# VectorE takes the first tile's low part ahead of the second tile's norm, in the front of a streaming encoder step

## Chip, cores and metric

The kernel is one program for one core of a Trainium2 chip. The metric is its device time in microseconds (us): the median over several runs of the unchanged program. Next to it stands one profiled execution, from which all single durations come. The engines are TensorE (PE in the profile; its weight loads are PEld), VectorE (DVE), ScalarE (ACT), GpSimd (POOL) and SyncE (SP), whose queue issues most DMAs. Each engine runs its own list of instructions in order; they meet only at semaphores.

## What is computed

One layer of a transformer-like trunk for 1024 prompt tokens and 8 x 16 sample tokens (1152 tokens, 9 tiles of 128), width 1024. What matters here is the first step of the layer:

```python
def layer(x, c, k_past, v_past, logf_past, conv_buf, h0, p):
    mod = jax.nn.silu(c) @ p['w_mod'] + p['b_mod']
    sh1, sc1, g1, sh2, sc2, g2 = jnp.split(mod, 6, axis=-1)
    h = modulate(rms_norm(x, p['norm1']), sh1, sc1)          # h * (1 + scale) + shift
    q, k, v, fl, xb, gb = jnp.split(h @ p['w_in'], SPLITS, axis=-1)
    ...                                                        # attention, recurrence, gates, output projection
    h2 = modulate(rms_norm(x, p['norm2']), sh2, sc2)
    x = x + g2[:, None, :] * hier_moe(h2, p)                   # 32 experts, top 2
```

Everything is float32. The outputs are the final norm of x, and the keys, values, log forget values and recurrent states.

## The kernel before

The program has several blocks; the change lies in the first, called the front here. It computes the modulation from c, norms and transposes the nine token tiles, and multiplies h by the value weights.

**Products in three parts.** A float32 number is split into a high part in the faster fp32r format and a low part, x - high. A product is hi*lo + lo*hi + hi*hi; `product3` (lines 441 to 449) issues three matmuls for each of the 8 chunks of 128 rows, in the order of lines 446, 447, 448. ScalarE makes the high parts by a copy (`put_h`, L592; `split_v`, L596) and VectorE or GpSimd the low parts by a subtraction (`lo_of`, whose instructions all carry L439).

**The front's stages.** TensorE computes the modulation rows (L781) and spreads them over partitions (L788, semaphores `bc_p` and `bc_s`). VectorE makes A1 = (1 + scale) * norm weight (L705 for the prompt, L714 for the samples) and ScalarE copies the shift, B1 (L608, L610). Then for each token tile t:

- ScalarE, `rms_tile(t)`: sum of squares and root (L586, L588);
- VectorE, `norm_tile(t)`: reciprocal (L679), multiplication by the reciprocal and A1 (L681), addition of B1 (L685), which raises `xn_made`. SyncE's load of tile t+2 waits for it (L467);
- TensorE, `turn_tile(t)`: waits for `xn_made` and makes 8 transposes (L798) into two PSUM banks, then raises `xn_T`;
- ScalarE, `put_h(t)`: the high part of the transposed tile (L592), raises `h_hi`;
- VectorE, `put_h(t)`: the low part (L439, h_lo from PSUM and h_hi), raises `h_lo`;
- TensorE, `v_product(t)`: 24 matmuls of 512 columns for half of the values, after `h_lo` has t+1.

**The value weights.** Their first half (n = 0) comes in four quarters k = 0 to 3, two chunks each. ScalarE makes the four high parts (`wv_hi` counts them); GpSimd makes the low parts of quarters 0 and 1, VectorE those of 2 and 3 with `split_v(0, 2)` and `split_v(0, 3)`. Product 0 meets quarter 2 at its 13th matmul and quarter 3 at its 19th. Only the first product waits for the weights' low parts.

**The orders written out by hand.** ScalarE: rms of tiles 0 and 1, quarter 0, B1 for the prompt and the samples, quarters 1 to 3, `put_h(0)`, `put_h(1)`, rms of tiles 2 and 3, and then a loop over the tiles. VectorE's order around the change is printed below (lines 702 to 726): after A1 it norms both first tiles, takes the low part of tile 0, quarters 2 and 3, the low part of tile 1, A1 for the samples and the norm of tile 2, and then enters its loop. TensorE:

```python
turn_tile(0)
turn_tile(1)
for t in range(NT):
    v_product(t)
    if t + 2 < NT:
        turn_tile(t + 2)
```

`turn_tile(2)` and later ones also wait for `h_lo` to have t-1. At the end of the front all engines meet at a barrier (`clear_semaphores`), and the next block starts.

Of the kernel before, what the change touches and what calls it, by code (L numbers as in the profile page):

```python
# [62 lines left out]
def trunk(nc, a, o):  # L63

    (y_p, y_s, k_p, v_p, lf_p, cv_p, h_p, k_s, v_s, lf_s, cv_s, h_s) = o
    with ExitStack() as ctx:
        sems = {}

        def sem(name):
            if name not in sems:  # L70
                sems[name] = nc.alloc_semaphore(name=name)
            return sems[name]
# [81 lines left out]
        def banks(b, n, parts=P):  # L154

            return PS[0:parts, b:b + n, :].rearrange("p b n -> p (b n)")
# [233 lines left out]
        raw_at = (("region1", R1, 0), ("region1", R1, 1), ("region1", R1, 2), ("region1", R1, 3), ("region3", R3, 0), ("region3", R3, 1))  # L390
        hi_at = (("region2", 0), ("region2", 1), ("region2", 2), ("region2", 3), ("region3", 2), ("region3", 3))
        ew = [view(R, UNIT * k, 4, 512) for _, R, k in raw_at]
        ewl = [part(f"ew_lo{u}", n, UNIT * k, 4, 512) for u, (n, _, k) in enumerate(raw_at)]
        ewh = [part(f"ew_hi{u}", n, UNIT * k, 4, 512) for u, (n, k) in enumerate(hi_at)]
        xg = [view(WR, D * j, D) for j in range(2)]
# [41 lines left out]
        def lo_of(eng, lo, x, hi):  # L437

            return eng.tensor_tensor(lo, x, hi.bitcast(F32), ALU.subtract)  # L439
# [18 lines left out]
        with nc.Block() as block:  # L458
# [208 lines left out]
            def _(e):  # L667
# [8 lines left out]
                def norm_tile(t):  # L676
                    j, k = t % 2, t // PT_
                    e.wait_ge(sem("rms"), t + 1)
                    nc.vector.reciprocal(rst[:, j:j + 1], rms[:, j:j + 1]).then_inc(sem("rst"), 1)  # L679
                    e.wait_ge(sem("rst"), t + 1)  # L680
                    stt(out=xn[j], in0=xt[j], scalar=rst[:, j:j + 1], in1=A1[k], op0=ALU.mult, op1=ALU.mult).then_inc(sem("xn_scaled"), 1)  # L681
                    if t == 0 or t == PT_:
                        e.wait_ge(sem("b1"), k + 1)
                    e.wait_ge(sem("xn_scaled"), t + 1)
                    tt(xn[j], xn[j], B1[k], ALU.add).then_inc(sem("xn_made"), 1)  # L685

                def put_h(t):
                    cols = slice(t * P, (t + 1) * P)
                    e.wait_ge(sem("h_hi"), t + 1)
                    lo_of(nc.vector, hTl[:, :, cols], banks(4 + 2 * (t % 2), 2).rearrange("p (c n) -> p c n", c=CH), hTh[:, :, cols]).then_inc(sem("h_lo"), 1)  # L690

                def split_v(n, k):
                    e.wait_ge(sem("wv_hi"), n * 4 + k + 1)
                    lo_of(nc.vector, wvl[n][:, 2 * k:2 * k + 2, :], wv[n][:, 2 * k:2 * k + 2, :], wvh[n][:, 2 * k:2 * k + 2, :]).then_inc(sem("wv_loD"), 1)
# [10 lines left out]
                stt(out=A1[0], in0=banks(6, 2), scalar=1.0, in1=N1, op0=ALU.add, op1=ALU.mult).then_inc(sem("a1"), 1)  # L705
                e.wait_ge(sem("a1"), 1)
                norm_tile(0)
                norm_tile(1)
                put_h(0)
                split_v(0, 2)  # L710
                split_v(0, 3)
                put_h(1)
                e.wait_ge(sem("bc_s"), 1)
# [240 lines left out]
        def mod_in(u):  # L954

            return (f"modv_w{u % 2}", u // 2 * 16 + 16) if u < 14 else (f"modv_w{u - 12}", 16)
        mod_done = {u1 - 1: n for n, (_, u1, _, _) in enumerate(MOD_SETS)}

        with nc.Block() as block:
# [2011 lines left out]
```

## Time and profile before

| | us |
|---|---|
| median of 3 runs | 2131.43 |
| lowest, highest run | 2130.34, 2134.16 |
| the profiled execution | 2129.92 |
| its span, first to last instruction | 2128.0 |
| TensorE busy | 2023.9 (95%) |
| VectorE busy | 1327.8 (62%) |
| ScalarE busy | 1070.3 (50%) |
| mean granted TensorE clock | 0.987 |

In a timeline row stand the start in us from the start of the span, the duration in us, engine, line, operation, the tiles out<-in, shapes and types, the number of instructions merged, and in brackets how long the engine sat idle before and what ended the idle time. A row of merged instructions reaches from the first one's start to the last one's end. Successive instructions of one engine overlap by about 0.1 us in the rows; a matmul's start-to-start distance is its real cost in a stream, its own duration is longer.

### The profile page before, as it was taken

How to read it: one execution, taken by the hardware profiler on the slowest of the kernel's cores; microseconds unless marked ns; L12 is line 12 of the kernel's file. 1: busy time of each engine (PE TensorE's matmuls, PEld its weight loads, DVE VectorE, ACT ScalarE, POOL GpSimd, SP SyncE). 2: the span in 40 equal slices, each digit the busy share in tenths (PEclk: the TensorE clock that was granted, in tenths of full speed). 3: DMA queues.
4: the chain of work that ended last, by engine and by line, in shares of the span. 5: the costliest groups of instructions: out<-in, count | busy, mean ns of one | idle time of the engine just before them, and what ended most of it. 6: DMA issues, size and time to landing. Idle time of an engine off the chain costs nothing. (4 is left out here: it accounts for less than half of the span.)

```text
span 2128.0 us, 30516 instructions
## 1 busy us (share of the span) xinstructions
PE 2023.9 (95%) x11897; PEld 1736.2 (82%) x11897; DVE 1327.8 (62%) x1778; ACT 1070.3 (50%) x1402; POOL 379.3 (18%) x282
## 2 busy tenths in 40 slices
PE   5999999999988999999999999999999999999996
PEld 2888888877755999989999999787788888888872
DVE  3623666665564355664453444477799888888985
ACT  3422444443445355664343333222677877777874
POOL 2001011111000222230110001232122222212215
PEclk9999999999999999999999999999999999999998
DMA  7323222243469111135454486335899999999987
GB/s 259 102 69 103 62 62 61 63 142 109 144 209 268 43 43 32 42 95 154 140 165 139 140 238 183 129 109 187 308 361 379 376 383 388 388 381 381 391 310 278
DMA packets 252020, 415.95 MB, mean 195 GB/s; under 512 B 23943, under 2 KB 192647, under 8 KB 226162
## 3 DMA queue, kind: packets, MB, share of 16 engines
q1 hardware_dynamic: 238018, 381.37, 52.0%
q0 software_dynamic: 10944, 24.01, 3.0%
q10 hardware_dynamic: 2928, 8.77, 1.2%
q8 instruction: 91, 1.49, 0.3%
q14 instruction: 39, 0.32, 0.0%
HBM read 382.65 MB, written 45.66 MB: 201 GB/s over the span
## 5 line engine op out<-in xcount | busy, mean ns | idle before, releaser
L439 DVE TENSOR_TENSOR ew_lo<-region,ew_hi 128x2048 fp32r<-128x2048 f32 x192 | 432.7, 2286 | 23.3 <-ACT ew_hi L2334 22.2
L2334 ACT ACTIVATE ew_hi<-region 128x2048 fp32r<-128x2048 f32 x192 | 367.8, 1919 | 117.2 <-DMA region<-in_w 115.3
L439 DVE TENSOR_TENSOR wm_lo<-weights,wm_hi 128x1024 fp32r<-128x1024 f32 x91 | 124.2, 1367 | 142.7 <-ACT wm_hi L1429 142.0
L2863 PE MATMUL PS<-ew_lo,xT_hi 128*128 128x512 f32 x512 | 202.9, 396 | 8.3 <-issue 7.2
L2865 PE MATMUL PS<-ew_hi,xT_hi 128*128 128x512 f32 x512 | 200.4, 391 | 0.0
L2864 PE MATMUL PS<-ew_hi,xT_lo 128*128 128x512 f32 x512 | 199.8, 390 | 0.0
L1429 ACT ACTIVATE wm_hi<-weights 128x1024 fp32r<-128x1024 f32 x92 | 97.2, 1057 | 129.6 <-DMA weights<-in_w_pa 69.9
L1284 ACT ACTIVATE region<-region,small 128x896 f32<-128x896 f32 (+7 forms) x128 | 98.4, 770 | 82.2 <-DVE small L1584 82.1
L446 PE MATMUL PS<-h_lo,wx_hi 128*128 128x384 f32 x384 | 132.5, 345 | 1.0 <-POOL wx_lo L439 1.0
L1584 DVE CUSTOM_DVE_ANT_0 region<-PS,region 128x896 f32<-128x896 f32 (+7 forms) x128 | 92.3, 755 | 60.8 <-PE PS L1855 60.2
L446 PE MATMUL PS<-h_lo,wm_hi 128*128 128x384 f32 x384 | 129.0, 336 | 0.0
L448 PE MATMUL PS<-h_hi,wx_hi 128*128 128x384 f32 x384 | 128.4, 334 | 0.0
L448 PE MATMUL PS<-h_hi,wm_hi 128*128 128x384 f32 x384 | 128.4, 334 | 0.0
L447 PE MATMUL PS<-h_hi,wx_lo 128*128 128x384 f32 x384 | 128.3, 334 | 0.0
L2231 POOL DMA_INDIRECT y_d<-weights,slots x32 | 76.1, 2378 | 270.7 <-ACT weights L2363 265.1
L447 PE MATMUL PS<-h_hi,wm_lo 128*128 128x384 f32 x368 | 122.9, 334 | 0.0
L2863 PEld LDWEIGHTS PS<-ew_lo,xT_hi 128*128 128x128 f32 x512 | 96.6, 189 | 29.9 <-issue 9.6
L2865 PEld LDWEIGHTS PS<-ew_hi,xT_hi 128*128 128x128 f32 x512 | 96.4, 188 | 20.6
L2864 PEld LDWEIGHTS PS<-ew_hi,xT_lo 128*128 128x128 f32 x512 | 96.6, 189 | 19.1
L2226 POOL DMA_INDIRECT weights<-h_d,slots x32 | 63.1, 1971 | 204.6 <-PE PS L2853 183.7
L2896 PE MATMUL PS<-ew_lo,hhT_hi 128*128 128x512 f32 x248 | 99.3, 401 | 0.0
L2898 PE MATMUL PS<-ew_hi,hhT_hi 128*128 128x512 f32 x248 | 97.0, 391 | 0.0
(449 smaller groups left out, 4850.0 us busy)
## 6 DMA issues: line engine op xcount, KB each, us to landing
region<-in_w SPq DMA_DIRECT2D x192, 1024.0 KB, 7.9
weights<-in_w_gate SPq DMA_DIRECT2D x46, 512.0 KB, 3.9
region<-in_w_mod SPq DMA_DIRECT2D x19, 1024.0 KB, 5.7
weights<-in_w_in SPq DMA_DIRECT2D x36, 512.0 KB, 3.9
weights<-in_w_pb SPq DMA_DIRECT2D x24, 512.0 KB, 5.1
weights<-in_w_pa SPq DMA_DIRECT2D x24, 512.0 KB, 3.7
region<-F_d SPq DMA_DIRECT2D x16, 512.0 KB, 6.8
region<-y_d SPq DMA_DIRECT2D x16, 512.0 KB, 10.2
```

Source lines behind the costliest of these rows:

```text
L439: return eng.tensor_tensor(lo, x, hi.bitcast(F32), ALU.subtract)
L446: mm(out, lh(c), rl(c), start=c == 0, stop=False)
L447: mm(out, ll(c), rh(c), start=False, stop=False)
L448: last = mm(out, lh(c), rh(c), start=False, stop=c == CH - 1)
L1284: act(row, row, ACT.Exp, scale=-1.0, bias=mn[:, u:u + 1], accum_out=ls[:, u:u + 1]).then_inc(sem(f"exp{hh}"), 1)
L1429: act(wmh[mix_slot[k]], wm[mix_slot[k]], ACT.Copy).then_inc(sem(f"wm_hi{mix_slot[k]}"), 1)
L2334: act(ewh[w], ew[w], ACT.Copy).then_inc(sem(f"eu_hi{w}"), 1)
L2863: mm(out, lh(c), ewl[w][:, c, :], start=first and c == 0, stop=False)
L2864: mm(out, ll(c), ewh[w][:, c, :], start=False, stop=False)
L2865: last = mm(out, lh(c), ewh[w][:, c, :], start=False, stop=end and c == 3)
L2896: mm(out, hi[:, c, :], ewl[w][:, q, :], start=c == 0, stop=False)
L2898: last = mm(out, hi[:, c, :], ewh[w][:, q, :], start=False, stop=c == 3)
```

## The change

VectorE's list in the front is put into another order; no instruction is added, removed or altered, and no other engine's list changes. The low part of quarter 2 and the low part of tile 0 now stand between the norms of tile 0 and tile 1. Before, they stood behind both norms, the low part of tile 0 first.

```diff
@@ -705,9 +705,9 @@
                 stt(out=A1[0], in0=banks(6, 2), scalar=1.0, in1=N1, op0=ALU.add, op1=ALU.mult).then_inc(sem("a1"), 1)
                 e.wait_ge(sem("a1"), 1)
                 norm_tile(0)
+                split_v(0, 2)
+                put_h(0)
                 norm_tile(1)
-                put_h(0)
-                split_v(0, 2)
                 split_v(0, 3)
                 put_h(1)
                 e.wait_ge(sem("bc_s"), 1)
```

## Rows read from the trace of the kernel before

**Rows 1.** The page: span and busy time of each engine.

```profile
span 2128.0 us, 30516 instructions
PE 2023.9 (95%) x11897; PEld 1736.2 (82%) x11897; DVE 1327.8 (62%) x1778; ACT 1070.3 (50%) x1402; POOL 379.3 (18%) x282
```

**Rows 2.** Windows: us, busy PE, PEld, DVE, ACT, POOL, granted clock, DMA share, GB/s.

```profile
0.00:50.00 50.00, 25.68 (x118) 9.53 (x119) 17.15 (x17) 16.95 (x23) 10.95 (x24) 0.90 0.77 276
50.00:100.00 50.00, 49.81 (x248) 41.53 (x248) 30.99 (x34) 21.33 (x32) 3.08 (x2) 1.00 0.29 95
100.00:150.00 50.00, 50.00 (x256) 43.06 (x255) 13.69 (x16) 12.66 (x17) 1.68 (x1) 1.00 0.19 56
```

**Rows 3.** Timeline of TensorE, 39 to 60 us.

```profile
39.78 1.09 PE L798 MATMUL PS<-ident,region 128*128 128x128 f32 x8 [2.54 <-DVE region L685]
44.35 1.97 PE L798 MATMUL PS<-ident,region 128*128 128x128 f32 x8 [3.47 <-DVE region L685]
45.97 0.78 PE L446 MATMUL PS<-wv_lo,h_hi 128*128 128x512 f32 x1
46.54 0.63 PE L447 MATMUL PS<-wv_hi,h_lo 128*128 128x512 f32 x1
46.97 0.63 PE L448 MATMUL PS<-wv_hi,h_hi 128*128 128x512 f32 x1
...
51.86 0.39 PE L447 MATMUL PS<-wv_hi,h_lo 128*128 128x512 f32 x1
52.09 0.39 PE L448 MATMUL PS<-wv_hi,h_hi 128*128 128x512 f32 x1
52.67 1.09 PE L798 MATMUL PS<-ident,region 128*128 128x128 f32 x8 [0.19 <-DVE region L685]
...
59.08 1.04 PE L798 MATMUL PS<-ident,region 128*128 128x128 f32 x8
```

**Rows 4.** Timeline of VectorE, 38 to 53 us.

```profile
38.50 1.22 DVE L685 TENSOR_TENSOR region<-region 128x1024 f32<-128x1024 f32 x1
39.65 0.16 DVE L679 RECIPROCAL small<-small 128x1 f32<-128x1 f32 x1
39.84 3.19 DVE L681 SCALAR_TENSOR_TENSOR region<-region,small 128x1024 f32<-128x1024 f32 x1
43.06 1.22 DVE L685 TENSOR_TENSOR region<-region 128x1024 f32<-128x1024 f32 x1
44.21 1.22 DVE L439 TENSOR_TENSOR h_lo<-PS,h_hi 128x1024 fp32r<-128x1024 f32 x1
45.34 2.35 DVE L439 TENSOR_TENSOR wv_lo<-weights,wv_hi 128x1024 fp32r<-128x1024 f32 x2
47.61 1.22 DVE L439 TENSOR_TENSOR h_lo<-PS,h_hi 128x1024 fp32r<-128x1024 f32 x1
48.74 1.22 DVE L714 SCALAR_TENSOR_TENSOR region<-PS,region 128x1024 f32<-128x1024 f32 x1
49.88 0.15 DVE L679 RECIPROCAL small<-small 128x1 f32<-128x1 f32 x1
50.06 1.29 DVE L681 SCALAR_TENSOR_TENSOR region<-region,small 128x1024 f32<-128x1024 f32 x1
51.39 1.23 DVE L685 TENSOR_TENSOR region<-region 128x1024 f32<-128x1024 f32 x1
```

**Rows 5.** Timeline of ScalarE, 38 to 50 us.

```profile
38.20 2.95 ACT L596 ACTIVATE wv_hi<-weights 128x1024 fp32r<-128x1024 f32 x3
41.05 1.02 ACT L592 ACTIVATE h_hi<-PS 128x1024 fp32r<-128x1024 f32 x1
46.35 1.02 ACT L592 ACTIVATE h_hi<-PS 128x1024 fp32r<-128x1024 f32 x1 [4.29 <-PE PS L798]
48.64 1.04 ACT L586 ACTIVATE region<-region 128x1024 f32<-128x1024 f32 x1
```

**Rows 6.** Timelines of GpSimd, of VectorE and of the SyncE queue, single rows.

```profile
39.33 2.62 POOL L439 TENSOR_TENSOR wv_lo<-weights,wv_hi 128x1024 fp32r<-128x1024 f32 x1 [2.75 <-ACT wv_hi L596]
99.28 2.40 POOL L439 TENSOR_TENSOR wv_lo<-region,wv_hi 128x1024 fp32r<-128x1024 f32 x1
99.52 3.24 DVE L439 TENSOR_TENSOR wv_lo<-region,wv_hi 128x1024 fp32r<-128x1024 f32 x1 [1.48 <-ACT wv_hi L596]
44.32 0.34 SPq L467 DMA_DIRECT2D region<-in_x_prompt  x1
```

**Rows 7.** Windows of 2 us, columns as in rows 2.

```profile
42.00:44.00 2.00, 0.00 (x0) 0.00 (x0) 1.97 (x2) 0.06 (x1) 0.00 (x0) 0.50 0.62 137
44.00:46.00 2.00, 1.65 (x9) 1.66 (x9) 2.00 (x3) 0.00 (x0) 0.00 (x0) 0.50 0.37 80
46.00:48.00 2.00, 2.00 (x7) 1.62 (x6) 2.00 (x3) 1.65 (x2) 0.00 (x0) 0.57 0.85 221
48.00:50.00 2.00, 2.00 (x10) 1.68 (x9) 2.00 (x3) 1.94 (x6) 0.00 (x0) 1.00 0.31 31
```

## What I predict, and from what

> **What bounds the kernel now.** The page comes first: TensorE is busy for 95% of the span, VectorE for 62% [rows 1]. The windows of 50 us then show where the rest is: TensorE works 25.68 of the first 50 us, and 49.81 and 50.00 in the next two [rows 2]. So the front's head, up to about 52 us, is a chain of waits, and what follows is a TensorE stream that starts when the head lets it and is only moved by what happens there.
>
> The third view is TensorE's timeline in that head [rows 3]. It turns tile 0 at 39.78, sits idle for 3.47 us until VectorE's addition L685, turns tile 1 at 44.35, and goes straight into product 0 at 45.97. Between 44.35 and 45.97 lie the 8 transposes at half clock (8 of them take 1.97 us, against 1.09 at the full clock), so product 0 follows the transposes without a gap. Its other input, the low part of tile 0, was ready at 44.21 + 1.22 = 45.43, which is 0.54 us before the product [rows 3, 4]. **What ends last is the norm of tile 1**: it ends at 43.06 + 1.22 = 44.28, and TensorE starts 0.07 later. The low part of tile 0 has slack, and TensorE's order puts `turn_tile(1)` ahead of product 0. The change takes up the part with slack and puts back the part without.
>
> The fourth view, VectorE's rows, tells why that norm is late [rows 4]. Its multiplication L681 takes 3.19 us at 39.84 and 1.29 us at 50.06, so 1.90 us are a stall. GpSimd's low part of quarter 1 runs from 39.33 to 41.95 [rows 6], and 41.95 + 1.08 = 43.03 is the end of that multiplication: it seems to begin when GpSimd ends.
>
> **The change, step by step.** Up to the end of norm 0 (38.50 + 1.22 = 39.72) nothing differs. Then, with times on the axis of the profiled execution:
>
> 1. *`split_v(0, 2)`* needs the third high part. ScalarE's three take 2.95 us from 38.20, so I put the second one's end (the third of the four quarters) near 38.20 + 2.95 x 2/3 = 40.2 [rows 5]. It could begin there, in the middle of GpSimd's subtraction. The nearest row for what happens then is the same instruction at 99.52: started 0.24 us behind a GpSimd subtraction it took 3.24 us and ended at 102.76, 1.08 after GpSimd's 99.28 + 2.40 = 101.68; unhindered, two of them take 2.35 us [rows 4, 6]. So I end it at 41.95 + 1.08 = 43.03, where the multiplication ended before. The bound below is no stall: 40.2 + 1.22 = 41.4. The stall is not removed, it is handed from one instruction to another.
>
> The Trainium skill says the same ("SBUF — State Buffer", "Who interferes with whom"): a VectorE instruction with two inputs in SBUF contends with a GpSimd instruction that reads SBUF, and whichever starts first keeps the shared ports for its whole length. By that rule the wait that the change fills isn't free for this instruction, though it would be for one with an input in PSUM. The two stalled rows agree with it (each ended 1.08 us behind GpSimd). If the rule didn't hold here, the result would be the first rival's below.
>
> 2. *`put_h(0)`* needs ScalarE's high part, ready at 41.05 + 1.02 = 42.07 [rows 5], so it isn't kept waiting. Successive independent instructions start 1.13 us apart (44.21 to 45.34 [rows 4]): it starts at 42.95 and ends at 44.17, which is 1.26 us earlier than before. Nobody uses that: TensorE is still in front of `turn_tile(1)`.
>
> 3. *`norm_tile(1)`* then runs from about 44.08. Norm 2, unhindered, takes 51.39 + 1.23 - 49.88 = 2.74 us [rows 4]. It ends at 46.8 instead of 44.28: **+2.5 us** at TensorE's transposes. The same from the other side: the path gets `put_h(0)` (+1.13) and an unhindered reciprocal and multiplication (0.16 + 1.28, about +1.4, the old one's slot being taken by the quarter).
>
> 4. *Behind it.* SyncE's load of tile 3 (44.32 [rows 6]) waits for the same semaphore, and so do the loads queued behind it on SP; all are 2.5 us later. Before, the tile was there when ScalarE squared it at 48.64, 4.32 us after the issue [rows 5, 6]; that square also moves by 2.5, since ScalarE's `put_h(1)` waits for the transposes, so the distance stays. The load of tile 2 is not moved. `split_v(0, 3)` ends near 47.9 and product 0 reaches its 19th matmul only after 50 us: cost nothing. VectorE then idles until `h_hi` of tile 1 (46.35 + 1.02 + 2.5 = 49.9), and its low part, A1 for the samples and norm 2 follow as before: norm 2 ends at 49.9 + (52.62 - 47.61) = 54.9, against 52.62.
>
> 5. *What is given back.* Before, product 0's last matmul started at 52.09 and the next slot, 0.23 us later, was 52.32, while `turn_tile(2)` started at 52.67: 0.35 us of waiting for norm 2. Now the slot is 52.32 + 2.5 = 54.8, and norm 2 with the same 0.05 us of signalling gives 54.95 to 55.0. So `turn_tile(2)` moves by 2.3 rather than 2.5 us. From there on TensorE streams: the next transposes, at 59.08, had no wait before them [rows 3], and the next 50 us are full [rows 2].
>
> 6. *The clock.* The granted clock is 0.50 from 42 us and reaches 1.00 near 47.7, 3.3 us after the transposes of tile 1 began; TensorE had worked without a pause since then [rows 3, 7]. I take the same 3.3 us of slow stretch behind the later start. Matmuls start 0.43 us apart at half clock (46.54 to 46.97) and 0.23 at full. A rise that comes up to 1.7 us later or earlier costs or gives at most 0.8 us. No row shows what a pause of 6.0 instead of 3.5 us does, but the clock was already at its low level in the shorter one, so a longer one can't lower it.
>
> **The sum:** 2.53 - 0.22 = 2.3 us. Later stages hang on TensorE's stream and on a barrier, so I let the shift through whole; if a later stage had slack for it, the end would be 0. The profiled execution, 2129.92 us (2.0 above its span, 1.5 below the median), becomes 2132.2, and the median 2131.43 becomes **2133.8 us**, +0.11%. A measurement of this kernel tells about 0.2% (4.3 us) from no change, so this is "the same", on the slow side.
>
> **Rivals.**
>
> *A: the quarter isn't held up.* It ends at 41.4, `put_h(0)` starts with `h_hi` at 42.1 and ends at 43.3, norm 1 runs from 43.2 to 46.0: +1.7 at the transposes, at most 0.2 given back, 2133.0 us. Against it stand both stalled rows. Chance 0.06.
>
> *B: slower by over 0.2%, the clock stays low.* Place: product 0. TensorE now pauses from 40.87 to 46.9, 6.0 us, before it starts. If the clock were not raised until product 0 is through, its 24 matmuls would take 24 x 0.43 = 10.3 us instead of 52.32 - 45.97 = 6.35, +4.0 on top of 2.3: 2137.7 us. It decides from about 4.3 - 2.3 = 2.0 us, that is 10 more matmuls at half rate (0.20 us each): a rise 4 us later than the 3.3 us of before. For it: the clock rises only some time after work begins. Against it: TensorE has no reason to pause once it has started. With whatever else hurts later stages, chance 0.10.
>
> *C: it is faster, by the order.* If product 0 waited for the low part of tile 0 last, its 1.26 us would be gained: 2130.2 us. Against it: the 0.54 us of slack and the order of TensorE's list. A faster result of over 0.2% has no mechanism I can see. Chance 0.03.
>
> *D: no effect at the end.* A later stage, held by something else than TensorE's stream, absorbs the shift: 2131.4. The full windows speak against it in the first 150 us. Chance 0.09.
>
> **Numbers.** Forecast 0.72, A 0.06, B 0.10, C 0.03, D 0.09. Range 2130.5 to 2137.0 us: the forecast with the clock's 0.8 us and the scatter of the runs (2130.3 to 2134.2), A and D, and the lower part of B's run-up. Faster by over 0.2%: 0.03; within: 0.87; slower: 0.10.
>
> **What would show it.** In the changed kernel's trace: the quarter's subtraction behind norm 0 takes about 2.8 us and ends 1.08 us behind GpSimd's; h_lo of tile 0 ends near 44.2 with nobody starting on it; norm 1 takes 2.7 us and ends near 46.8; TensorE is idle 6.0 us before the transposes of tile 1; product 0 starts near 48.5 and `turn_tile(2)` near 55.0. The prediction is wrong if TensorE starts the transposes of tile 1 before 46, if the clock is still low at 52 us, or if the 2.3 us are there at 60 us and missing at the end.

## The result and the profile after

| | median, us | runs | ratio to before, 95% interval |
|---|---|---|---|
| before | 2128.96 | 11 | |
| changed | 2140.91 (2128.68 to 2146.65) | 11 | 1.0032 [1.0019, 1.0046] |

The changed kernel is slower by 0.32%, 6.8 us by the ratio, where I had forecast 0.11%. Its median lies above my range (2130.5 to 2137.0), and so does 1.0032 times the 2131.43 us that I started from (2138.3). The quotient of the two medians is larger still, 1.0056 (12.0 us). Here and below I go by the ratio, which comes with an interval. The profiled execution of the changed kernel is the slowest of its 11 runs (2146.65 us). It has a span of 2144.8 us, 16.8 us more than the one of before. Two traces can show 16.8 us of difference and hold several causes. So the first question is how much of it is the change's, and the experiments below are mostly about that.

First the place of the change. The timeline of VectorE, of GpSimd and of TensorE in the changed kernel (columns as in the rows of before):

```profile
39.57 1.23 DVE L685 TENSOR_TENSOR region<-region 128x1024 f32<-128x1024 f32 x1
41.30 2.80 DVE L439 TENSOR_TENSOR wv_lo<-weights,wv_hi 128x1024 fp32r<-128x1024 f32 x1 [0.50 <-ACT wv_hi L596]
44.02 1.21 DVE L439 TENSOR_TENSOR h_lo<-PS,h_hi 128x1024 fp32r<-128x1024 f32 x1
45.16 0.15 DVE L679 RECIPROCAL small<-small 128x1 f32<-128x1 f32 x1
45.34 1.29 DVE L681 SCALAR_TENSOR_TENSOR region<-region,small 128x1024 f32<-128x1024 f32 x1
46.66 1.23 DVE L685 TENSOR_TENSOR region<-region 128x1024 f32<-128x1024 f32 x1
...
40.40 2.62 POOL L439 TENSOR_TENSOR wv_lo<-weights,wv_hi 128x1024 fp32r<-128x1024 f32 x1 [3.92 <-ACT wv_hi L596]
```

```profile
40.85 1.97 PE L798 MATMUL PS<-ident,region 128*128 128x128 f32 x8 [2.56 <-DVE region L685]
47.94 1.97 PE L798 MATMUL PS<-ident,region 128*128 128x128 f32 x8 [5.12 <-DVE region L685]
49.56 0.78 PE L446 MATMUL PS<-wv_lo,h_hi 128*128 128x512 f32 x1
...
56.66 1.04 PE L798 MATMUL PS<-ident,region 128*128 128x128 f32 x8
```

Everything in this execution is 1.08 us later already at the end of norm 0 (40.80 against 39.72), before the change has acted. Times in the front are therefore best counted from the end of norm 0. From there the transposes of tile 1 start at 7.14 us, against 4.62 in [rows 3, 4]: +2.52. The quarter's subtraction takes 2.80 us and ends at 44.10, 1.08 behind GpSimd's end at 43.02. The low part of tile 0 is ready at 45.23, and nothing starts on it until 49.56. The 3.47 us of idle time ahead of the transposes of tile 1 [rows 3] have become 5.12.

The windows of 50 us, in which the third number from the right is the granted clock, show where the rest of the 16.8 us is. Of the changed kernel:

```profile
50.00:100.00 50.00, 50.00 (x244) 41.70 (x244) 32.19 (x34) 21.76 (x35) 0.00 (x0) 0.97 0.27 82
200.00:250.00 50.00, 49.40 (x346) 40.40 (x347) 28.97 (x71) 20.95 (x44) 3.39 (x4) 0.94 0.10 30
700.00:750.00 50.00, 48.39 (x285) 44.62 (x284) 10.36 (x12) 11.53 (x21) 12.85 (x14) 0.88 0.17 45
```

and of the kernel before, the last two:

```profile
200.00:250.00 50.00, 49.62 (x385) 42.28 (x386) 33.12 (x86) 23.19 (x55) 5.34 (x4) 1.00 0.10 29
...
700.00:750.00 50.00, 49.35 (x275) 47.45 (x274) 19.42 (x19) 20.12 (x27) 9.78 (x8) 1.00 0.13 34
```

In the changed kernel the clock is at its low level, 1.2 GHz, in parts of two later stretches in which the trace of before has 2.4 GHz throughout. The low stretch near 200 us costs 2.9 us against the trace of before; the third trace of the kernel before, below, has it too and loses 2.8 us there. The second one lies in the stage of short matmuls for the samples' attention and looks so. Windows of 5 us, the changed kernel and then the kernel before:

```profile
690.00:695.00 5.00, 3.88 (x24) 1.61 (x24) 2.20 (x11) 1.44 (x5) 0.00 (x0) 0.61 0.77 214
695.00:700.00 5.00, 4.50 (x55) 2.43 (x53) 1.31 (x7) 1.37 (x4) 0.00 (x0) 0.50 0.16 47
700.00:705.00 5.00, 4.33 (x53) 2.00 (x51) 0.00 (x0) 3.03 (x5) 1.61 (x1) 0.50 0.00 0
705.00:710.00 5.00, 4.06 (x16) 3.67 (x14) 0.29 (x1) 0.65 (x2) 3.78 (x7) 0.50 0.35 105
```

```profile
670.00:680.00 10.00, 8.62 (x99) 6.20 (x103) 5.00 (x15) 3.88 (x10) 0.87 (x3) 0.83 1.00 279
680.00:685.00 5.00, 4.50 (x81) 2.32 (x76) 2.60 (x12) 2.74 (x10) 0.00 (x0) 1.00 0.74 244
685.00:690.00 5.00, 3.83 (x69) 2.06 (x59) 2.24 (x9) 2.62 (x9) 0.00 (x0) 1.00 0.41 102
```

Matching the same matmul in both traces, the changed kernel is 8.4 us behind at 573.5 us of the trace of before, 5.3 us at 678.9 us (the trace of before has a short dip of its own in between) and 14.0 us at 696.6 us, when the next stage streams. So 8.8 us are lost here, 5.6 net of the earlier dip, some 640 us behind the change and in code that is the same. Of the 8.8, 6.3 fall behind the first matmul of the low stretch, where the changed kernel is 7.7 us behind. The stretch lasts 20.5 us and ends 14.5 us behind, so it costs some 7 us. The rest is lost ahead of it, 0.9 of it in one wait for VectorE. By the same matching only 3.9 us of the 16.8 are there at 60 us, and 1.08 of these were there before the change acted.

### The profile page after: what moved, and what is told of

Same layout as the page of the kernel before. It is cut to its first block and busy times, and to the rows that moved or that the text cites. A ratio compares the mean times of both kernels' runs of the same rounds, so it can differ in the third digit from the quotient of the medians.

```text
span 2144.8 us, 30516 instructions
## 1 busy us (share of the span) xinstructions
PE 2039.7 (95%) x11897; PEld 1746.0 (81%) x11897; DVE 1326.0 (62%) x1778; ACT 1069.3 (50%) x1402; POOL 371.3 (17%) x282
## 5 line engine op out<-in xcount | busy, mean ns | idle before, releaser
L2865 PEld LDWEIGHTS PS<-ew_hi,xT_hi 128*128 128x128 f32 x512 | 96.1, 188 | 20.5
L2231 POOL DMA_INDIRECT y_d<-weights,slots x32 | 65.5, 2046 | 262.8 <-ACT weights L2363 257.3
## 6 DMA issues: line engine op xcount, KB each, us to landing
region<-y_d SPq DMA_DIRECT2D x16, 512.0 KB, 10.2
```

What stands on the lines that cost most here:

```text
L2865: last = mm(out, lh(c), ewh[w][:, c, :], start=False, stop=end and c == 3)
```

## The experiments

Two theories stood at the start. **Shift**: the order moves TensorE's stream by about 2.5 us, the end moves by as much, and the rest of the two traces' distance is chance. **Later**: a late front makes later stages slower, so that 2.5 us become 7 or more. A third, **clock**, said that the longer pause keeps TensorE's clock low in the front.

All ratios are to runs of the kernel before on the same chip, with their 95% interval. "t1" and "t2" are the starts of the transposes of tile 1 and tile 2, in us behind the end of norm 0, each read from the profiled execution: the row of L798 (L800 or L802 where lines are added) less the end of the first row of L685 (L687) behind A1. They are taken before rounding and can differ by 0.01 from what the rows give (4.62 in the trace of before). The first two cuts of code are against the kernel before, the next two against the changed kernel, the last two against the kernel before again.

**The kernel before against itself** (before_again, before_third; no edit).

> The kernel before, unchanged, timed against itself. It measures what two sets of runs of one program differ by. All theories: a ratio of 1.000. If it is off by over 0.001, the ratio of 1.0032 of the changed kernel is partly scatter. Its trace should show the transposes of tile 1 4.6 us behind the end of norm 0 (44.35 - 39.72 before).

> The kernel before against itself again: 1.000. The trace: transposes of tile 1 at 4.6 us behind the end of norm 0. If the low clock between 680 and 710 us is chance and not the change's doing, it is as likely to be found here as in the changed kernel (3.4 us or none in two traces of the kernel before so far, 20.5 us in both of the changed one).

Measured: 1.0009 [0.9995, 1.0023] and 1.0011 [0.9995, 1.0027]. Both intervals hold 1, and both lie to the same side by as much as I had forecast for the change. The 35 runs of the kernel before beside the first went from 2124.9 to 2143.1 us, 18 us apart. The three runs that I had before the prediction were 3.8 us apart. t1 was 4.61 and 4.61, t2 13.92 and 13.01 (12.94 in the trace of before): even in one program t2 differs by 1 us, which the clock does during product 0. Neither trace had a low clock between 680 and 710 us.

**The changed kernel again** (after_again, after_third, after_fourth; no edit).

> The changed kernel again. Theory 'shift' (the new order moves product 0 by about 2.5 us and later stages take over what they get, the rest of the 16.7 us between the two traces being chance): ratio 1.0010 to 1.0015, median near 2132, and a trace in which the distance to the kernel before is near 3 us at 200 us and at 1400 us. Theory 'clock' (the longer pause keeps the clock low behind it): up to 2 us more in the front, ratio to 1.002. Theory 'later' (the shift of the front makes a later stage slower): ratio 1.003 to 1.006, and again some 6 us lost between 660 and 710 us.

> The changed kernel a third time. Its first two ratios were 1.0032 [1.0019, 1.0046] and 1.0011 [0.9994, 1.0029]; the dose gave 10.1 us more in the front and 1.0064. Theory 'shift': 1.0010 to 1.0015 in the mean of this and the next. Theory 'more than the shift' (some 4 us on top that the first ratio holds and the second does not): 1.003. The trace: transposes of tile 1 near 7.1 us and turn_tile(2) near 15.3 to 15.9 us behind the end of norm 0.

> The same program as after_third, for a second set of runs: same expectation. What the two differ by is what the runs can't tell from nothing.

Measured: 1.0011 [0.9994, 1.0029], 1.0017 [1.0001, 1.0033] and 1.0012 [0.9999, 1.0025]. t1 was 7.14, 7.15 and 7.13; t2 15.26, 15.69 and 16.05. The time between 680 and 710 us settles the largest piece of the first trace: after_again had the low clock again,

```profile
685.00:690.00 5.00, 3.69 (x26) 1.47 (x30) 2.41 (x12) 1.26 (x4) 0.00 (x0) 0.53 0.80 213
690.00:695.00 5.00, 4.50 (x54) 2.37 (x53) 1.11 (x4) 1.37 (x4) 0.00 (x0) 0.50 0.09 27
695.00:700.00 5.00, 4.10 (x52) 2.00 (x51) 0.00 (x0) 3.18 (x6) 1.86 (x1) 0.50 0.00 0
```

but after_third, the same program, had the full clock there,

```profile
690.00:695.00 5.00, 3.62 (x60) 1.82 (x56) 2.53 (x12) 1.98 (x7) 0.00 (x0) 1.00 0.77 224
695.00:700.00 5.00, 3.82 (x80) 2.17 (x72) 1.07 (x4) 2.90 (x9) 0.00 (x0) 1.00 0.21 52
700.00:705.00 5.00, 3.14 (x30) 2.60 (x24) 0.29 (x1) 1.59 (x4) 4.81 (x3) 1.00 0.35 105
```

So the long low stretch is not a property that the changed order always has. Two kernels further below have it as well: quarter_only for 20.5 us, and pool_later, whose front is ahead of the kernel before, for 10.2 us. A row of each, quarter_only first:

```profile
690.00:695.00 5.00, 3.83 (x46) 1.95 (x39) 0.82 (x3) 1.28 (x5) 0.00 (x0) 0.50 0.05 14
...
695.00:700.00 5.00, 4.31 (x13) 3.94 (x14) 0.29 (x1) 0.47 (x2) 3.51 (x7) 0.50 0.35 105
```

Of the eight traces of all experiments with a later front than before, three have a stretch of over 10 us there; of the six others one has. Whether a later front makes it more frequent, these numbers can't tell. The granted clock averaged over whole runs shows no sign of it: 0.9826 in the 36 repeats of the changed kernel, 0.9830 in the 24 of the kernel before.

**Half of the change: the quarter alone** (quarter_only).

```diff
                 norm_tile(0)
+                split_v(0, 2)
                 norm_tile(1)
                 put_h(0)
-                split_v(0, 2)
                 split_v(0, 3)
```

> Only the low part of quarter 2 stands between the two norms; the low part of tile 0 is back behind norm 1. Stall handed on: the quarter takes about 2.8 us, norm 1 no longer stalls, and the transposes of tile 1 start 6.0 us behind the end of norm 0 (4.6 before, 7.1 in the changed kernel). Theory 'shift': +1.4 us, ratio 1.0006. Theory 'later': as the changed kernel, 1.003 or more, although the shift is smaller.

Measured: t1 6.01, t2 14.13, ratio 1.0017 [1.0002, 1.0032]. VectorE's timeline shows the stall handed on, 2.80 us for the quarter and 1.28 for the multiplication:

```profile
40.96 2.80 DVE L439 TENSOR_TENSOR wv_lo<-weights,wv_hi 128x1024 fp32r<-128x1024 f32 x1 [0.51 <-ACT wv_hi L596]
43.68 0.15 DVE L679 RECIPROCAL small<-small 128x1 f32<-128x1 f32 x1
43.86 1.28 DVE L681 SCALAR_TENSOR_TENSOR region<-region,small 128x1024 f32<-128x1024 f32 x1
```

The place is as forecast; the time decides nothing, since its interval holds 1.0006 and 1.003. The profiled execution has the long low stretch at 684 to 705 us.

**The other half: the low part of tile 0 alone** (low_part_only).

```diff
                 norm_tile(0)
-                norm_tile(1)
                 put_h(0)
+                norm_tile(1)
                 split_v(0, 2)
```

> Only the low part of tile 0 stands between the two norms; quarter 2 is back behind them. It waits for ScalarE's high part, 2.4 to 3.1 us behind the end of norm 0 depending on the clock during the first transposes; then the transposes of tile 1 start 6.3 to 7.0 us behind the end of norm 0, though VectorE has 1.2 us less work ahead of norm 1 than in the changed kernel: GpSimd is through by then, so nothing stalls. Theory 'shift': +1.6 to +2.4 us, ratio 1.0008 to 1.0012. Theory 'later': 1.003 or more.

Measured: t1 6.96, t2 15.08, ratio 1.0005 [0.9989, 1.0021]. This half waits for ScalarE instead of GpSimd and costs nearly as much as both together (t1 7.14):

```profile
38.43 1.22 DVE L685 TENSOR_TENSOR region<-region 128x1024 f32<-128x1024 f32 x1
42.69 1.22 DVE L439 TENSOR_TENSOR h_lo<-PS,h_hi 128x1024 fp32r<-128x1024 f32 x1 [3.03 <-ACT h_hi L592]
...
38.47 3.40 POOL L439 TENSOR_TENSOR wv_lo<-weights,wv_hi 128x1024 fp32r<-128x1024 f32 x1 [2.01 <-ACT wv_hi L596]
```

The two costs don't add: the quarter alone gave t1 +1.39, the low part alone +2.34, both +2.52. In this trace the quarter is nearly free beside the low part, because the transposes of tile 0 ran slowly (1.88 us) and `h_hi` came late. Where they run at the full clock it isn't: in after_third (1.09 us) ScalarE's high part ended 2.33 us behind norm 0, and the low part started only at 3.23, behind the quarter. There the low part would have come some 0.9 us sooner without the quarter; that is worked out from the rows, not run.

**A dose** (after_plus8).

```diff
                 split_v(0, 2)
+                e.wait_ge(sem("h_hi"), 1)
+                for _k in range(8):
+                    lo_of(nc.vector, ...the operands of put_h(0)...).then_inc(sem("dose"), 1)
+                    e.wait_ge(sem("dose"), _k + 1)
                 put_h(0)
                 norm_tile(1)
```

> The changed kernel with a known dose: the subtraction of tile 0's low part stands 9 times in place of once, each waiting for the one before, ahead of norm 1 (the 8 added ones make the same numbers again). At 1.2 to 1.3 us each that is 9.6 to 10.5 us more at the transposes of tile 1. Theory 'shift' (the end moves by what the transposes of tile 1 move): with the 2.3 us of the changed kernel 12 to 13 us, ratio 1.0055 to 1.0062. Theory 'absorbed' (later stages take up part of a late front): well below, 1.003 or less. Theory 'later' (a late front makes later stages slower): 1.008 or more.

Measured: 1.0064 [1.0043, 1.0085], 13.7 us. t1 was 17.21, which is 12.6 more than before:

```profile
42.62 11.28 DVE L439 TENSOR_TENSOR h_lo<-PS,h_hi 128x1024 fp32r<-128x1024 f32 x9
...
56.59 1.97 PE L802 MATMUL PS<-ident,region 128*128 128x128 f32 x8 [16.06 <-DVE region L685]
```

12.6 us are 1.0059, inside the interval, which reaches from 9.2 to 18.1 us. "Absorbed" (1.003 or less) is out. "Later" as I had put it, 1.008 or more, is at the interval's edge (1.0085), and its factor of two or three on the whole shift (25 us or more, 1.012) is out. A fixed loss of some 4 us on top of the shift (1.0079) is not ruled out by this run. The end moves by what the front moves, from 3.4 us less to 5.5 us more.

**The pause filled** (after_filled).

```diff
+                e.wait_ge(sem("b1"), 2)
+                e.wait_ge(sem("wv_hi"), 1)
+                for _k in range(3):
+                    mm(PS[:, 0, :], wvh[0][:, 0, 0:P], wvh[0][:, 0, :], start=True, stop=True)
                 turn_tile(0)
+                for _k in range(11):
+                    mm(PS[:, 0, :], wvh[0][:, 0, 0:P], wvh[0][:, 0, :], start=True, stop=True)
                 turn_tile(1)
```

> The changed kernel with 3 matmuls of 512 columns ahead of the transposes of tile 0 and 11 in TensorE's pause behind them; their result is overwritten and nothing waits for them. They keep TensorE at work for 2.5 us (full clock) to 4.7 us (half) of the pause of 5 to 6 us. If the low clock behind the pause costs much, as theory 'clock' has it, the transposes of tile 1 and product 0 run faster: product 0 in 5.5 instead of 6.1 to 6.9 us. I expect norm 2 to be the next late thing then, so that turn_tile(2) comes at most 0.9 us sooner: ratio 1.0005 to 1.0012 by theory 'shift'. By theory 'clock' 1.000.

Measured: 1.0028 [1.0012, 1.0043]; t1 7.15, t2 15.19.

```profile
41.54 4.11 PE L821 MATMUL PS<-wv_hi 128*128 128x512 f32 x11
47.53 1.72 PE L798 MATMUL PS<-ident,region 128*128 128x128 f32 x8 [1.88 <-DVE region L685]
48.91 0.78 PE L446 MATMUL PS<-wv_lo,h_hi 128*128 128x512 f32 x1
...
55.57 1.04 PE L798 MATMUL PS<-ident,region 128*128 128x128 f32 x8
```

With the pause cut from 5 to 1.88 us the transposes still ran slow, and t2 gained 0.1 to 0.9 us against the four traces of the changed kernel (15.26 to 16.05). The clock rose during the added matmuls and was low again right behind the short pause:

```profile
44.00:46.00 2.00, 1.65 (x7) 0.99 (x5) 1.97 (x3) 0.00 (x0) 0.00 (x0) 0.89 0.02 2
46.00:48.00 2.00, 0.47 (x4) 0.47 (x5) 1.97 (x3) 0.00 (x0) 0.00 (x0) 0.96 0.00 0
48.00:50.00 2.00, 2.00 (x9) 1.81 (x8) 0.61 (x1) 0.71 (x1) 0.00 (x0) 0.50 0.71 201
```

So product 0 took 6.66 us and not the 5.5 that I had expected at best. "Clock" forecast 1.000 and is out. The stronger evidence against it is product 0 itself, from its first matmul to its last slot: 6.35, 7.68 and 6.77 us in the three traces of the kernel before, 7.10, 6.46, 6.92 and 7.29 in the four of the changed one, 6.9 in the mean of either. In these traces the longer pause cost nothing by the clock in the front. The ratio is higher than "shift" gives (1.0012 at most) and its interval only touches that; what made these runs slower I don't know.

**The stall taken away** (pool_later). VectorE's order is that of before; GpSimd's quarter 1 also waits for norm 1.

```diff
                 for n in range(2):
                     for k in range(2):
                         e.wait_ge(sem("wv_hi"), n * 4 + k + 1)
+                        if n == 0 and k == 1:
+                            e.wait_ge(sem("xn_made"), 2)
                         lo_of(e, ...)
```

> The kernel before, VectorE's order untouched, but GpSimd's subtraction of quarter 1 also waits for the end of norm 1. If the two instructions stall each other, norm 1's multiplication takes 1.3 in place of 3.2 us and the transposes of tile 1 start 2.7 us behind the end of norm 0 (4.6 before). The stall goes to quarter 2 on VectorE: it ends some 6.1 us behind norm 0, and by that norm 2 gets later against product 0, so turn_tile(2) comes only 0.6 us sooner than before. Ratio 0.9995 to 0.9999. If the stall had another cause, 4.6 stays and so does the time.

Measured: t1 2.71, t2 12.35, ratio 0.9998 [0.9982, 1.0014].

```profile
40.45 1.28 DVE L683 SCALAR_TENSOR_TENSOR region<-region,small 128x1024 f32<-128x1024 f32 x1
41.77 1.23 DVE L687 TENSOR_TENSOR region<-region 128x1024 f32<-128x1024 f32 x1
...
43.05 1.97 PE L800 MATMUL PS<-ident,region 128*128 128x128 f32 x8 [0.68 <-DVE region L687]
52.70 1.09 PE L800 MATMUL PS<-ident,region 128*128 128x128 f32 x8 [1.70 <-DVE region L687]
```

The multiplication takes 1.28 in place of 3.19 us [rows 4] and t1 falls by 1.9 us. That shows the stall's cause, which was only inferred before. Part of the stall turns up behind it: the two quarters' subtractions on VectorE, beside GpSimd's now, take 3.13 us in place of 2.35. At t2 0.6 of it is left: TensorE now waits 1.70 us for norm 2, the next late thing.

**A version that takes both away** (norm_sooner, norm_sooner_again): GpSimd as above, and

```diff
                 norm_tile(0)
                 norm_tile(1)
                 put_h(0)
                 split_v(0, 2)
-                split_v(0, 3)
                 put_h(1)
-                e.wait_ge(sem("bc_s"), 1)
-                stt(out=A1[1], ...)
+                split_v(0, 3)
                 norm_tile(2)
+                e.wait_ge(sem("bc_s"), 1)
+                stt(out=A1[1], ...)
```

> As pool_later, and VectorE's order behind norm 1 is: low part of tile 0, quarter 2, low part of tile 1, quarter 3, norm 2, and only then A1 for the samples. What pool_later leaves late, norm 2, ends about 11 us behind norm 0 in place of 12.9: turn_tile(2) comes 1.9 us sooner than in the kernel before. Ratio 0.999, under what the runs can tell from none; the trace decides.

> norm_sooner again. First 0.9989 [0.9974, 1.0005] with 2.1 us less in the front than the kernel before. Theory 'shift': 0.9990. If it is chance, 1.000.

Measured: 0.9989 [0.9974, 1.0005] and 0.9991 [0.9975, 1.0007]; t1 2.71 and 2.71, t2 11.34 and 11.34.

```profile
42.52 1.97 PE L800 MATMUL PS<-ident,region 128*128 128x128 f32 x8 [1.13 <-DVE region L687]
...
51.15 1.03 PE L800 MATMUL PS<-ident,region 128*128 128x128 f32 x8
```

By t2 TensorE's stream is 1.6 to 2.6 us ahead of the three traces of the kernel before and 3.9 to 4.7 ahead of the changed one. Both ratios are on the side of faster by the forecast 0.1%, and neither interval leaves 1 out: better than both kernels in the trace, not shown to be faster than the kernel before in time.

## Why the prediction was right or wrong

**Right: what bounds the front.** TensorE's stream hangs on the norm of tile 1 and not on the low part of tile 0. The low part was ready 4.3 us before anyone used it.

**Right: the handed-on stall and the shift of t1** (steps 1 to 3). 2.53 us were forecast, 2.52 measured, in four traces of the changed kernel 2.51 to 2.54. The quarter ended 1.08 us behind GpSimd's subtraction, as in both stalled rows of before. That agrees with the rule of the Trainium skill ("SBUF — State Buffer", "Who interferes with whom") by which two such instructions exclude each other, and pool_later showed the mechanism. Rival A is out, and so is C: nobody started on the earlier low part.

**Nearly right: t2** (steps 5 and 6). I forecast 2.3 us; the first pair of traces gives 15.87 - 12.94 = 2.9. The mean of the four changed traces, 15.72, less the mean of the three of before, 13.29, is 2.4. The clock's 0.8 us either way was about the size: in the changed trace norm 2 ended at 15.21 and TensorE was still in product 0. That the longer pause can't lower the clock further was right for the front, though for a less tidy reason than I gave: in the first changed trace even the transposes of tile 0 ran at half clock (1.97 us against 1.09 in [rows 3]), so the state of the clock there varies from run to run. My 6.0 us of idle time were 5.12 for the same reason, and 6.00 in after_third, where those transposes took 1.09 us.

**Right: the rest of the kernel lets the shift through.** The dose says so, and rival D is out as the main effect. Rival B, which had product 0 wholly at half clock, is out: the clock rose within it in every trace. The first ratio fell where B had put its number, over 0.2%, but without B's mechanism.

**Wrong: the scatter, and so the range and part of the chances.** I took the scatter from the three runs shown (2130.3 to 2134.2) and gave the clock 0.8 us in all. The term that I left out is the clock in later stages, where TensorE has short matmuls with small gaps. The low level there comes or doesn't come in the same program, and it cost some 7 of the 8.8 us that the first changed trace lost between 679 and 697 us (on the axis of before). The range had to be wider by several us on the slow side, and the chance of a measured slowdown of over 0.2% larger than 0.10; the mean clock of 0.987 over the whole span was a hint that I didn't price. The 0.11% agrees with the repeats all the same (0.08 to 0.19% below), since low stretches come in runs of both kernels.

**What the change costs, then.** Four ratios of the changed kernel are 1.0032, 1.0011, 1.0017 and 1.0012. Weighted by their intervals they give 1.0019, 4 us, and 1.0013 without the first. The kernel before against itself gave 1.0010 in the mean of two. On the chip where both ran, the changed kernel's runs had means of 2136.8, 2137.3 and 2135.8 us, and the repeats of the kernel before 2134.7 and 2134.9: 1.8 us. Against the 35 and 35 other runs of the kernel before there (2133.8 and 2134.0) it is 2.7 us. The traces of the front say 2.4 us. So 2 to 4 us slower, 0.1 to 0.2%, is what the runs support; the first ratio's 6.8 us were not met again. Whether a part of it beyond the shift is real, perhaps through how often the clock falls later, stays open.

## What to carry to other kernels

When work is moved into a wait on one engine, ask of the next engine which of its inputs comes last and in which order it takes them. Here the part that was brought forward had slack, and the part that paid for it had none. A wait in an engine's rows may also be a stall that goes with the resource and not with the instruction; moving another instruction into it hands it on. Here only moving the other holder (GpSimd) took it off the path, and part of it came back where it mattered less. And before a forecast of 0.1%, run the kernel against itself: three runs 4 us apart said nothing of the 18 us over which 35 of them spread.

## What the runs showed of the hardware

- The stall between VectorE and GpSimd works both ways. GpSimd's subtraction takes 2.35 us alone (first row below, the trace of before); started 0.04 us behind VectorE's addition with two inputs in SBUF it took 3.40 (low_part_only), 1.05 us more, and the addition lasts 1.22. In all eleven traces in which GpSimd's second subtraction begins during norm 0's addition, it ends 2.21 to 2.23 us behind the end of that addition, whether it began 1.2 us ahead of that end or 0.4. That fits t1 of the changed kernel repeating to 0.02 us though GpSimd's start does not. In after_fourth both directions follow each other: the addition holds GpSimd, then GpSimd holds the quarter until 1.08 us behind its own end (the other rows). VectorE's subtraction with one input in PSUM ran beside GpSimd's in its usual 1.22 us.

```profile
34.22 2.35 POOL L439 TENSOR_TENSOR wv_lo<-weights,wv_hi 128x1024 fp32r<-128x1024 f32 x1 [26.92 <-ACT wv_hi L596]
...
37.23 1.23 DVE L685 TENSOR_TENSOR region<-region 128x1024 f32<-128x1024 f32 x1
38.37 3.38 DVE L439 TENSOR_TENSOR wv_lo<-weights,wv_hi 128x1024 fp32r<-128x1024 f32 x1
...
37.26 3.41 POOL L439 TENSOR_TENSOR wv_lo<-weights,wv_hi 128x1024 fp32r<-128x1024 f32 x1 [1.31 <-ACT wv_hi L596]
```

The rows of norm_sooner for the last sentence, VectorE and GpSimd:

```profile
42.48 1.22 DVE L439 TENSOR_TENSOR h_lo<-PS,h_hi 128x1024 fp32r<-128x1024 f32 x1
...
42.61 2.36 POOL L439 TENSOR_TENSOR wv_lo<-weights,wv_hi 128x1024 fp32r<-128x1024 f32 x1 [6.26 <-DVE region L687]
```

- TensorE's clock differs between executions of one program at the same place. In the three repeats of the changed kernel it was low for nearly all of 685 to 705 us, full from 680 to 710 us, and low for a few us only (3.4, at 679 us). Over the 35 runs of the kernel before beside before_again the mean granted clock goes from 0.978 to 0.987, and the slower runs are those with the lower clock (correlation -0.73, about half of the spread). That spread is more than any order of the front without added work is worth here.
